# Attention: the next head's queries transposed in eight pieces, one in each tile, instead of twice at the change of heads

## The chip, the cores and the metric

The kernel runs on one core of a Trainium2 chip. The core has four engines that compute: TensorE (PE in the rows; PEld is its weight load), VectorE (DVE), ScalarE (ACT) and GpSimd (POOL). Each works through its own list of instructions in order, and they wait for each other through semaphores. TensorE writes its results to PSUM, a small memory of eight banks of 512 floats a partition; all else lies in SBUF.

The metric is the device time of one run in microseconds, as the median of several runs.

## What is computed

The whole kernel is a stack of layers on 1024 tokens of width 1024: a block with a Fourier mixer beside differential attention, a block with a short convolution, and a block with pooling and a convolved feed-forward net. The change concerns the attention alone. It has 4 heads, each with two halves m of 64 features; 1024 queries see 1280 keys (256 of a context, 1024 of their own):

```python
def diff_attention(q, k, v, lam):
    b, n = q.shape[:2]
    nblk = n // Q_BLOCK
    qb = q.reshape(b, nblk, Q_BLOCK, H_DIFF, 2, DH).swapaxes(0, 1)

    def one_block(qblk):
        s = jnp.einsum('bqhmd,bkhmd->bhmqk', qblk, k,
                       preferred_element_type=jnp.float32) * ATTN_SCALE
        p = jax.nn.softmax(s, axis=-1)
        a = p[:, :, 0] - lam * p[:, :, 1]
        return jnp.einsum('bhqk,bkhv->bqhv', a.astype(v.dtype), v)
```

## The kernel before

**Heads and tiles.** Attention goes head by head, and in a head by 8 tiles t of 128 queries. For each tile and half, TensorE multiplies the queries with all 1280 keys (`scores`, L1183, 6 matmuls into three banks; `score[0]` lies in banks 0 to 2, `score[1]` in banks 3 to 5). VectorE takes the maximum of each row (`peaks`, L1494), ScalarE the exponentials with their sum (`exps`, L853). VectorE joins both halves to one weight matrix `mixed`: `combine` (L1500) computes the factor and mixes the first 512 keys, `combine_rest` (L1521) the other 768. TensorE transposes `mixed` in three rounds of 4, 4 and 2 blocks of 128 keys (`turn`, L1199), all through one bank, `MIX_BANK` 6; the rounds are copied out to `mixed_t` one by one, the first by VectorE (`turn_out`, L1525), the second and third by ScalarE (`turn_out`, L862). Round 2 uses only the first half of that bank. TensorE then multiplies with the values (`values`, L1215, into bank 7), and ScalarE scales the result (`finish`, L871).

**What sets the order.** The order on each engine is written out by hand. On TensorE `tile_step` (L1229) does, for tile t: scores of half 0, round 1 of tile t - 2, scores of half 1, round 2 of t - 2, its values, and round 0 of t - 1. VectorE's `tile_step` (L1535) does maximum of half 0, `combine` of t - 1, maximum of half 1, `combine_rest` of t - 1, and the copy of its round 0. ScalarE's `tiles` (L886) does the copies of rounds 1 and 2 of t - 2, both exponentials of t, and `finish` of t - 2. `tiles` runs this for t = 2 to 7; tiles 0 and 1 of the next head belong to the code of the head change. Heads 0 to 2 run in a loop with the head change at its end, so there are three of these; the last head stands behind the loop.

**The head change.** A score product needs queries and keys with the features on the partitions, so both are transposed when a head begins: `turn_k` (L1170, 10 transposes for each half, into the place of that half's scores) and `turn_q` (L1177, 8 for each half, into the same place after the keys have been read). Products run as sums of high and low parts. ScalarE writes the high part (`high_k` L486, `high_q` L490, which also applies the scale), VectorE the low part (`low_k` L495, `low_q` L500, for the queries on 64 partitions). GpSimd copies the next head's columns twice beside each other ahead of that (L966). So at a change the new head's first scores wait for keys of both halves, then for queries.

Of the kernel before, what the change touches and what calls it, by code (L numbers as in the profile page):

```python
# [14 lines left out]
ALU = mybir.AluOpType  # L15
ACT = mybir.ActivationFunctionType
# [4 lines left out]
P = 128  # L21
D = 1024
KT = D // P
SEQ = 1024
# [32 lines left out]
def program(nc, a, out):  # L57
    ctx = ExitStack()
    with ctx:
# [430 lines left out]
        def high_q(act, h, m, src, q="q"):  # L490

            act.wait_ge(sem(q + "_turned"), h * 2 + m + 1)
            act.activation(q_turned[:, m, :], src, ACT.Copy, scale=ATTN_SCALE).then_inc(sem(q + "_high"), 1)
# [6 lines left out]
        def low_q(dve, h, m, src, q="q"):  # L500

            dve.wait_ge(sem(q + "_high"), h * 2 + m + 1)
            upper = q_turned[DH:P, m, :]
            dve.scalar_tensor_tensor(out=upper, in0=src[DH:P, :], scalar=ATTN_SCALE, in1=upper.bitcast(F32),
                                     op0=ALU.mult, op1=ALU.subtract).then_inc(sem(q + "_low"), 1)
# [18 lines left out]
        credited += [x + state for x in "kq" for state in ("_twice", "_turned", "_high", "_low")]  # L524
# [33 lines left out]
        def even_projections():  # L558
            with ExitStack() as st:
# [53 lines left out]
                with nc.Block(name="even_in") as block:  # L613
# [93 lines left out]
                    def _(act):  # L707
# [154 lines left out]
                        def turn_out(h, t, i):  # L862
# [6 lines left out]
                               .then_inc(sem(f"mix_copied{i}"), 1)  # L869

# [50 lines left out]
                        with act.Fori(0, HEADS - 1) as h:  # L921
                            tiles(h)
                            for m in range(2):
                                high_k(act, h + 1, m, score[m])
                            turn_out(h, L2, 1)
                            high_q(act, h + 1, 0, score[0][:, 0:SEQ])
                            finish(h, L2 - 1)
                            turn_out(h, L2, 2)
                            high_q(act, h + 1, 1, score[1][:, 0:SEQ])
# [26 lines left out]
                    def _(pool):  # L956
# [9 lines left out]
                        with pool.Fori(1, HEADS) as h:  # L966
                            for name, dst, src in (("k", k_head, k_nat), ("q", q_head, q_nat)):

                                pool.wait_ge(sem(name + "_turned"), h * 2)
# [8 lines left out]
                    def _(pe):  # L978
# [198 lines left out]
                        def turn_q(h, m):  # L1177
# [21 lines left out]
                        def turn(h, t, i):  # L1199
# [2501 lines left out]
```

## Time and profile before

| | us |
|---|---|
| median of 3 runs | 1808.62 |
| lowest and highest run | 1808.35, 1814.71 |
| span of the profiled execution, first to last instruction | 1803.4 |
| TensorE busy | 1742.9 (97%) |
| VectorE busy | 1212.7 (67%) |
| ScalarE busy | 800.6 (44%) |
| GpSimd busy | 759.5 (42%) |

The profile is of one execution; of its own time the page gives the span alone, and the median of the runs lies 5.2 us above it. The rows below come from views of its trace. In a timeline each row is an instruction, or a merged group of equal ones, with its start in us from the beginning of the span, its length, engine, source line, operation, what it writes and reads, and the shape; behind it in brackets stands the idle time of the engine just before, and what ended that. Lengths of neighbours overlap a little, since an engine starts the next instruction before the last has fully ended; the step from start to start is therefore what an engine needs for one.

### The profile page before, as it was taken

The numbers are of one execution on the slowest core, as the hardware profiler recorded it, in microseconds if no ns is written. First come the engines' busy times: TensorE is split into PE (matmuls) and PEld (weight loads), VectorE is DVE, ScalarE is ACT, GpSimd is POOL, SyncE is SP. The second block draws the span as 40 slices with busy tenths as digits, with TensorE's granted clock in tenths as the row PEclk, the third lists the DMA queues.
The fourth block names the chain that finished last, engine by engine and source line by source line (L and its number), as shares of the span: only waits on it lengthen the run. The fifth ranks groups of instructions, "written<-read, shape, count | busy, mean of one in ns | idle before, by whom it ended". The sixth has DMA issues, their size and how long they took to land.

```text
span 1803.4 us, 22828 instructions
## 1 busy us (share of the span) xinstructions
PE 1742.9 (97%) x8677; PEld 1461.8 (81%) x8677; DVE 1212.7 (67%) x1390; ACT 800.6 (44%) x1253; POOL 759.5 (42%) x450
## 2 busy tenths in 40 slices
PE   6999999989998899999999999999999999999999
PEld 4788887888888688788888889978888888878887
DVE  3734799578898616854545743786666667689865
ACT  3522222667677325533333432754435444444443
POOL 2332422000001142466666520548999999810000
PEclk8999999999999999999999999999999999999999
DMA  9567123000000731222221611303232232286433
GB/s 358 204 216 238 48 83 117 4 24 1 0 0 1 245 106 47 59 82 59 60 81 59 198 59 47 117 24 106 82 93 83 72 92 82 85 329 223 147 122 123
DMA packets 165385, 188.32 MB, mean 104 GB/s; under 512 B 9454, under 2 KB 117543, under 8 KB 165159
## 3 DMA queue, kind: packets, MB, share of 16 engines
q1 hardware_dynamic: 165287, 187.00, 31.7%
q8 instruction: 64, 1.05, 0.2%
q14 instruction: 34, 0.28, 0.1%
HBM read 152.37 MB, written 34.60 MB: 104 GB/s over the span
## 4 chain that ended last, share of the span: by engine, by line
PE 53%; DVE 4%; ACT 2%; issue 1%; DMA 1%; SPq 0%; ACTq 0%; DVEq 0%
PE ps L3217 20%; PE ps L2225 15%; PE ps L3268 10%; PE ps L2285 5%; PE ps L3568 1%; PE ps L3230 1%; DVE cv_lo_p L132 1%; DVE up_lo_p L132 1%; DVE residual L2147 0%; ACT residual L3404 0%; PE ps L3234 0%; DVE residual L3126 0%; DMA w_raw<-in_ffn_w_out 0%; ACT cv_hi_p L129 0%; ACT residual L1964 0%
## 5 line engine op out<-in xcount | busy, mean ns | idle before, releaser
L3217 PE MATMUL ps<-up_hi_p,st_hi_p 128*128 128x512 f32 x560 | 218.7, 391 | 2.9 <-ACT residual L2935 2.9
L3217 PE MATMUL ps<-up_lo_p,st_hi_p 128*128 128x512 f32 x560 | 218.5, 390 | 0.0
L3217 PE MATMUL ps<-up_hi_p,st_lo_p 128*128 128x512 f32 x560 | 218.3, 390 | 0.0
L3268 PE MATMUL ps<-down_ring 128*128 128x512 f32 x924 | 210.9, 390 | 2.8 <-DVE down_ring L132 2.6
L3268 PEld LDWEIGHTS ps<-down_ring 128*128 128x128 f32 x924 | 173.0, 188 | 40.5 <-issue 4.0
L132 POOL TENSOR_TENSOR in_lo<-in_raw,in_hi 128x512 fp32r<-128x512 f32 (+1 forms) x54 | 96.9, 1803 | 215.5 <-ACT in_hi L129 215.5
L2225 PE MATMUL ps<-cv_hi_p,cv_st_hi_p 128*128 128x512 f32 x392 | 153.2, 391 | 2.7 <-ACT residual L1943 2.7
L2225 PE MATMUL ps<-cv_hi_p,cv_st_lo_p 128*128 128x512 f32 x392 | 153.0, 390 | 0.0
L2225 PE MATMUL ps<-cv_lo_p,cv_st_hi_p 128*128 128x512 f32 x392 | 153.0, 390 | 0.0
L2067 DVE TENSOR_TENSOR residual<-ps,residual 128x512 f32<-128x512 f32 x70 | 48.3, 691 | 120.0 <-PE ps L2225 120.0
L132 POOL TENSOR_TENSOR st_lo_p<-up_raw,st_hi_p 128x512 fp32r<-128x512 f32 x68 | 101.7, 1499 | 64.4 <-ACT st_hi_p L129 64.4
L3217 PEld LDWEIGHTS ps<-up_hi_p,st_hi_p 128*128 128x128 f32 x560 | 105.5, 188 | 25.4 <-issue 3.3
L3217 PEld LDWEIGHTS ps<-up_lo_p,st_hi_p 128*128 128x128 f32 x560 | 105.6, 189 | 21.9
L3217 PEld LDWEIGHTS ps<-up_hi_p,st_lo_p 128*128 128x128 f32 x560 | 105.6, 189 | 21.9
L3068 DVE TENSOR_TENSOR residual<-ps,residual 128x512 f32<-128x512 f32 x100 | 68.4, 686 | 69.5 <-PE ps L3217 69.2
L1497 DVE TENSOR_REDUCE neg_peak<-ps 128x1 f32<-128x1280 f32 x64 | 95.2, 1487 | 9.8 <-PE ps L1195 8.6
L983 PE MATMUL ps<-in_hi,h_hi 128*128 128x512 f32 x256 | 99.8, 390 | 1.6 <-issue 0.9
L983 PE MATMUL ps<-in_hi,h_lo 128*128 128x512 f32 x256 | 99.6, 389 | 0.0
L983 PE MATMUL ps<-in_lo,h_hi 128*128 128x512 f32 x256 | 99.6, 389 | 0.0
L859 ACT ACTIVATE prob<-ps,neg_peak 128x1280 f32<-128x1280 f32 x64 | 84.9, 1326 | 29.5 <-DVE neg_peak L1497 29.2
L3087 DVE SCALAR_TENSOR_TENSOR residual<-residual,cols 128x1023 f32<-128x1023 f32 x44 | 72.5, 1648 | 35.8 <-ACT residual L2949 29.8
L132 POOL TENSOR_TENSOR cv_st_lo_p<-cv_raw,cv_st_hi_p 128x512 fp32r<-128x512 f32 x50 | 74.7, 1501 | 51.8 <-ACT cv_st_hi_p L129 51.7
(396 smaller groups left out, 4232.4 us busy)
## 6 DMA issues: line engine op xcount, KB each, us to landing
up_raw<-in_ffn_w_in SPq DMA_DIRECT2D x44, 512.0 KB, 5.0
w_raw<-in_ffn_w_out SPq DMA_DIRECT2D x66, 256.0 KB, 2.8
cv_raw<-in_odd_w_in SPq DMA_DIRECT2D x32, 512.0 KB, 5.5
in_raw<-in_even_w_in SPq DMA_DIRECT2D x48, 256.0 KB, 3.9
y_scratch<-residual SPq DMA_DIRECT2D x22, 512.0 KB, 2.6
ada_raw<-in_ada_w SPq DMA_DIRECT2D x16, 512.0 KB, 9.1
square<-in_ada_w SPq DMA_DIRECT2D x16, 512.0 KB, 4.3
rest_odd<-in_ada_w SPq DMA_DIRECT2D x16, 512.0 KB, 4.4
```

The lines of the kernel that those rows point to most:

```text
L132: return eng.tensor_tensor(dst, src, high.bitcast(F32), ALU.subtract).then_inc(done, 1)
L859: act.activation(prob[:, t % 2, m, :], place(h, t, m), ACT.Exp, bias=neg_peak[:, t, m:m + 1], accum_out=total[:, t, m:m + 1]).then_inc(sem ...
L983: last = pe.matmul(ps[:, bank, :], x[:, k, r * P:(r + 1) * P], w[:, n % RING, :], start=(k == 0 and x is x_hi and w is in_hi), stop=(k == ...
L1497: dve.tensor_reduce(neg_peak[:, t, m:m + 1], place(h, t, m), AX_X, ALU.max, negate=True)\
L2067: dve.tensor_tensor(dst, ps[:, bank(g, p), :], base, ALU.add).then_inc(sem(name), 1)
L2225: last = pe.matmul(out, w[a_], x[b_], start=(first and a_ == 0 and b_ == 0), stop=(stop and a_ == 1), skip_group_check=skip)
L2285: last = pe.matmul(ps[:, 2 * (d % 4) + c, :], w[a_], x[k][:, c * BANK:(c + 1) * BANK], start=(k == 0 and a_ == 0 and x is y_hi), stop=(k = ...
L3068: dve.tensor_tensor(dst, ps[:, bank(j, p), :], base, ALU.add).then_inc(sem(name), 1)
L3087: dve.scalar_tensor_tensor(out=y[:, 1:SEQ], in0=x[:, 0:SEQ - 1], scalar=col(FFN_TAP1, first + j), in1=y[:, 1:SEQ], op0=ALU.mult, op1=ALU.a ...
L3217: last = pe.matmul(ps[:, bank(j, p), :], w[p][:, kk * P:(kk + 1) * P], x[p][:, kk, :], start=(first and w is st_hi and x is up_hi), stop=( ...
L3230: pe.matmul(ps[:, plain_bank(j, kind, side), :], part[FIRST_SLOT[j][kind, half]][:, ks], x_hi, start=(kk == 0 and half == 0 and part is st ...
L3268: last = pe.matmul(ps[:, 4 * (i % 2) + m, :], slot[:, s, m * P:(m + 1) * P], slot[:, x, :], start=(k == 0 and s == 0 and x == 2 and DOWN[i ...
```

## The change

The queries of head h + 1 are no longer transposed at the head change. They go in eight pieces, each of two tiles of one half (256 queries), one in every tile of head h. `q_piece(p)` gives the place of a piece: it is transposed into the second half of `MIX_BANK`, and written to the part of `q_turned` whose queries have been scored already. On TensorE the two transposes stand ahead of round 2 in `turn`; on ScalarE the high part follows the copy of round 2; on VectorE the low part stands between the second maximum and `combine_rest`. Round 0 of the next tile overwrites the whole bank and so waits for the low part (`q_low`). The scores of every second tile wait for their piece. GpSimd copies the queries of the next head once all eight pieces of the head before it are transposed. At the head change the order is new on all three engines: `combine` stands between the low parts of the two key halves, and the values of tile 6 lie between turns and scores.

```diff
         def low_q(dve, h, p):
+            dst, src = q_piece(p)
+            dve.wait_ge(sem("q_high"), h * PIECES + p + 1)
+            upper = dst[DH:P, :]
...
+        PIECES = 8
+        def q_piece(p):
+            b = p // 2 * 2 * P
+            return q_turned[:, p % 2, b:b + 2 * P], ps[:, MIX_BANK, 2 * P:4 * P]
+        def high_q(act, h, p):
+            dst, src = q_piece(p)
+            act.wait_ge(sem("q_turned"), h * PIECES + p + 1)
+            act.activation(dst, src, ACT.Copy, scale=ATTN_SCALE).then_inc(sem("q_high"), 1)
...
+                            if i == LAST and not isinstance(h, int):
+                                high_q(act, h + 1, t)
...
-                            for m in range(2):
-                                high_k(act, h + 1, m, score[m])
+                            high_k(act, h + 1, 0, score[0])
+                            finish(h, L2 - 1)
                             turn_out(h, L2, 1)
-                            high_q(act, h + 1, 0, score[0][:, 0:SEQ])
-                            finish(h, L2 - 1)
+                            high_k(act, h + 1, 1, score[1])
                             turn_out(h, L2, 2)
-                            high_q(act, h + 1, 1, score[1][:, 0:SEQ])
...
-                                pool.wait_ge(sem(name + "_turned"), h * 2)
+                                pool.wait_ge(sem(name + "_turned"), h * (2 if name == "k" else PIECES))
...
-                            pe.wait_ge(sem("k_low"), h * 2 + m + 1)
-                            pe.wait_ge(sem("q_twice"), h * 2 + m + 1)
-                            turn_rows(pe, score[m], q_head[:, m], RT).then_inc(sem("q_turned"), 1)
+                        def turn_q(h, p):
+                            pe.wait_ge(sem("q_twice"), h * 2 + p % 2 + 1)
+                            for i in range(2):
+                                last = pe.transpose(q_piece(p)[1][:, i * P:(i + 1) * P],
+                                                    q_head[:, p % 2, p // 2 * 2 + i, :, :].rearrange("p a d -> p (a d)"), ident[:, :])
+                            last.then_inc(sem("q_turned"), 1)
...
+                            if t % 2 == 0:
+                                pe.wait_ge(sem("q_low"), h * PIECES + t + m + 1)
                             if t == 0:
-                                pe.wait_ge(sem("q_low"), h * 2 + m + 1)
+                                pe.wait_ge(sem("k_low"), h * 2 + m + 1)
...
                                 pe.wait_ge(sem(f"mix_copied{LAST}"), n + CREDIT)
+                                if t == 0 or not isinstance(h, int):
+                                    pe.wait_ge(sem("q_low"), (h + 1) * PIECES + t)
...
+                            if i == LAST and not isinstance(h, int):
+                                turn_q(h + 1, t)
...
                             turn(h, L2, 1)
-                            turn_q(h + 1, 0)
+                            values(h, L2, 0)
                             turn(h, L2, 2)
-                            turn_q(h + 1, 1)
-                            for m in range(2):
-                                scores(h + 1, 0, m)
-                            for i in range(3):
-                                values(h, L2, i)
+                            values(h, L2, 1)
+                            scores(h + 1, 0, 0)
+                            values(h, L2, 2)
+                            scores(h + 1, 0, 1)
...
                             peaks(h, t, 1)
+                            if t >= 2 and not isinstance(h, int):
+                                low_q(dve, h + 1, t - 2)
+                            if t == 1:
+                                low_q(dve, h, L1)
...
-                            for m in range(2):
-                                low_k(dve, h + 1, m, score[m])
-                            for m in range(2):
-                                low_q(dve, h + 1, m, score[m][:, 0:SEQ])
-                            tile_step(h + 1, 0, h, L1)
+                            low_k(dve, h + 1, 0, score[0])
+                            combine(h, L1)
+                            low_k(dve, h + 1, 1, score[1])
+                            low_q(dve, h + 1, L2)
+                            peaks(h + 1, 0, 0)
+                            combine_rest(L1)
+                            peaks(h + 1, 0, 1)
+                            turn_out(h, L1)
```

The lists of the engines show what moved. In these rows `ps` is PSUM, `ident` the unit matrix of a transpose, `mixed_t` the turned weights, `residual` in a values row the tensor that holds the values, and the names behind "waits" are semaphores. First TensorE in a tile of the loop, from round 2 to round 0 of the next tile; before:

```order
L1211 MATMUL ps<-ident,mixed 128x128 [waits mix_copied1]
L1211 MATMUL ps<-ident,mixed 128x128
L1223 MATMUL ps<-residual,mixed_t 128x128 [waits o_scaled,mix_copied0]
L1223 MATMUL ps<-residual,mixed_t 128x128 x3
L1223 MATMUL ps<-residual,mixed_t 128x128 [waits mix_copied1]
L1223 MATMUL ps<-residual,mixed_t 128x128 x3
L1223 MATMUL ps<-residual,mixed_t 128x128 [waits mix_copied2]
L1223 MATMUL ps<-residual,mixed_t 128x128
L1204 REGISTER_ALU
L1211 MATMUL ps<-ident,mixed 128x128 [waits mix_copied2,mixed]
```

and after:

```order
L1191 MATMUL ps<-ident,q_head 128x128 [waits q_twice,mix_copied1]
L1191 MATMUL ps<-ident,q_head 128x128
L1229 MATMUL ps<-ident,mixed 128x128 x2
L1241 MATMUL ps<-residual,mixed_t 128x128 [waits o_scaled,mix_copied0]
L1241 MATMUL ps<-residual,mixed_t 128x128 x3
L1241 MATMUL ps<-residual,mixed_t 128x128 [waits mix_copied1]
L1241 MATMUL ps<-residual,mixed_t 128x128 x3
L1241 MATMUL ps<-residual,mixed_t 128x128 [waits mix_copied2]
L1241 MATMUL ps<-residual,mixed_t 128x128
L1221 REGISTER_ALU [waits mix_copied2,mixed]
L1229 MATMUL ps<-ident,mixed 128x128 [waits q_low]
```

Two transposes of `q_head` now stand ahead of round 2 and take over its wait, and round 0 (the last row) has a third wait, `q_low`. Next VectorE in the same tile; before, from the first maximum to the copy of round 0:

```order
L1497 TENSOR_REDUCE neg_peak<-ps 128x1 [waits scored0]
L1505 RECIPROCAL inverse<-total 128x2 [waits exped1,exped0]
L1507 SCALAR_TENSOR_TENSOR weight<-total,neg_lam,inverse 128x1 [waits inverted]
L1517 SCALAR_TENSOR_TENSOR mixed<-prob,weight 128x512 [waits mix_turned2,weighed]
L1497 TENSOR_REDUCE neg_peak<-ps 128x1 [waits scored1]
L1517 SCALAR_TENSOR_TENSOR mixed<-prob,weight 128x768
L1532 COPY mixed_t<-ps 128x512 [waits o_done,mix_turned0]
```

and after, from the factor on:

```order
L1524 SCALAR_TENSOR_TENSOR weight<-total,neg_lam,inverse 128x1 [waits inverted]
L1534 SCALAR_TENSOR_TENSOR mixed<-prob,weight 128x512 [waits mix_turned2,weighed]
L1514 TENSOR_REDUCE neg_peak<-ps 128x1 [waits scored1]
L511 REGISTER_ALU
L513 SCALAR_TENSOR_TENSOR q_turned<-ps,q_turned 64x256 [waits q_high]
L1534 SCALAR_TENSOR_TENSOR mixed<-prob,weight 128x768
L1549 COPY mixed_t<-ps 128x512 [waits o_done,mix_turned0]
```

A low part of 64 x 256 stands between the second maximum and the rest of the mix. Last VectorE at the head change, from the low part of the first key half to the copy of round 0 of the last tile; before:

```order
L497 TENSOR_TENSOR k_turned<-ps,k_turned 128x1280 [waits k_high]
L496 REGISTER_ALU
L497 TENSOR_TENSOR k_turned<-ps,k_turned 128x1280 [waits k_high]
L504 SCALAR_TENSOR_TENSOR q_turned<-ps,q_turned 64x1024 [waits q_high] x2
L1496 ISA
L1497 TENSOR_REDUCE neg_peak<-ps 128x1 [waits scored0]
L1505 RECIPROCAL inverse<-total 128x2 [waits exped1,exped0]
L1507 SCALAR_TENSOR_TENSOR weight<-total,neg_lam,inverse 128x1 [waits inverted]
L1517 SCALAR_TENSOR_TENSOR mixed<-prob,weight 128x512 [waits mix_turned2,weighed]
L1497 TENSOR_REDUCE neg_peak<-ps 128x1 [waits scored1]
L1517 SCALAR_TENSOR_TENSOR mixed<-prob,weight 128x768
L1532 COPY mixed_t<-ps 128x512 [waits o_done,mix_turned0]
```

and after:

```order
L505 TENSOR_TENSOR k_turned<-ps,k_turned 128x1280 [waits k_high]
L1522 RECIPROCAL inverse<-total 128x2 [waits exped1,exped0]
L1524 SCALAR_TENSOR_TENSOR weight<-total,neg_lam,inverse 128x1 [waits inverted]
L1534 SCALAR_TENSOR_TENSOR mixed<-prob,weight 128x512 [waits mix_turned2,weighed]
L504 REGISTER_ALU
L505 TENSOR_TENSOR k_turned<-ps,k_turned 128x1280 [waits k_high]
L511 REGISTER_ALU
L513 SCALAR_TENSOR_TENSOR q_turned<-ps,q_turned 64x256 [waits q_high]
L1514 TENSOR_REDUCE neg_peak<-ps 128x1 [waits scored0]
L1534 SCALAR_TENSOR_TENSOR mixed<-prob,weight 128x768
L1514 TENSOR_REDUCE neg_peak<-ps 128x1 [waits scored1]
L1549 COPY mixed_t<-ps 128x512 [waits o_done,mix_turned0]
```

The two low parts of 64 x 1024 are gone, one of 64 x 256 is there, and `combine` (reciprocal, weight, first mix) has moved up between the two key halves.

## Rows read from the trace of the kernel before

**Rows 1.** Busy us by stretch: length, PE, PEld, DVE, ACT, POOL (instructions), clock, DMA share, GB/s.

```profile
376.90:412.83 35.93, 35.78 (x252) 33.16 (x253) 31.75 (x42) 24.10 (x50) 0.00 (x0) 0.96 0.00 1
...
432.42:467.18 34.76, 34.56 (x255) 31.92 (x254) 32.73 (x43) 25.75 (x55) 0.00 (x0) 1.00 0.00 0
467.18:486.77 19.59, 16.33 (x122) 14.50 (x121) 16.40 (x19) 12.95 (x23) 4.48 (x4) 1.00 0.00 0
```

**Rows 2.** Timeline of TensorE in one tile of the second head.

```profile
455.54 1.41 PE L1195 MATMUL ps<-k_turned,q_turned 128*128 128x512 f32 x6
...
457.14 1.41 PE L1195 MATMUL ps<-k_turned,q_turned 128*128 128x512 f32 x6
458.39 0.38 PE L1211 MATMUL ps<-ident,mixed 128*128 128x128 f32 x2
458.61 2.40 PE L1223 MATMUL ps<-residual,mixed_t 128*128 x20
460.84 0.60 PE L1211 MATMUL ps<-ident,mixed 128*128 128x128 f32 x4
461.19 1.40 PE L1195 MATMUL ps<-k_turned,q_turned 128*128 128x512 f32 x6
462.67 0.63 PE L1211 MATMUL ps<-ident,mixed 128*128 128x128 f32 x4
```

**Rows 3.** Timeline of VectorE in the same tile.

```profile
456.99 1.49 DVE L1497 TENSOR_REDUCE neg_peak<-ps 128x1 f32<-128x1280 f32 x1 [0.38 <-PE ps L1195]
458.40 0.15 DVE L1505 RECIPROCAL inverse<-total 128x2 f32<-128x2 f32 x1
...
459.51 1.48 DVE L1497 TENSOR_REDUCE neg_peak<-ps 128x1 f32<-128x1280 f32 x1
460.91 1.01 DVE L1517 SCALAR_TENSOR_TENSOR mixed<-prob,weight 128x768 f32<-128x768 f32 x1
461.83 0.68 DVE L1532 COPY mixed_t<-ps 128x512 f32<-128x512 f32 x1
```

**Rows 4.** Timeline of ScalarE in the same tile.

```profile
457.42 0.60 ACT L867 ACTIVATE mixed_t<-ps 128x512 f32<-128x512 f32 x1 [0.28 <-PE ps L1211]
458.81 0.38 ACT L867 ACTIVATE mixed_t<-ps 128x256 f32<-128x256 f32 x1 [0.79 <-PE ps L1211]
...
461.03 1.33 ACT L859 ACTIVATE prob<-ps,neg_peak 128x1280 f32<-128x1280 f32 x1 [0.53 <-DVE neg_peak L1497]
```

**Rows 5.** Timeline of TensorE at the second head change and its end.

```profile
467.18 2.35 PE L470 MATMUL ps<-ident,k_head 128*128 128x128 f32 x20
...
476.56 1.42 PE L1195 MATMUL ps<-k_turned,q_turned 128*128 128x512 f32 x6 [0.34 <-DVE q_turned L504]
...
486.77 1.41 PE L1195 MATMUL ps<-k_turned,q_turned 128*128 128x512 f32 x6
```

**Rows 6.** Timeline of ScalarE at the second head change.

```profile
468.48 2.37 ACT L488 ACTIVATE k_turned<-ps 128x1280 fp32r<-128x1280 f32 x2 [0.38 <-PE ps L470]
...
473.34 0.36 ACT L876 ACTIVATE fq<-ps,inverse 128x128 f32 x1
...
473.93 0.39 ACT L867 ACTIVATE mixed_t<-ps 128x256 f32<-128x256 f32 x1
...
478.06 1.33 ACT L859 ACTIVATE prob<-ps,neg_peak 128x1280 f32<-128x1280 f32 x1 [2.82 <-DVE neg_peak L1497]
```

**Rows 7.** Timeline of VectorE at the second head change.

```profile
469.74 2.89 DVE L497 TENSOR_TENSOR k_turned<-ps,k_turned 128x1280 fp32r<-128x1280 f32 x2 [1.57 <-ACT k_turned L488]
...
475.27 1.23 DVE L504 SCALAR_TENSOR_TENSOR q_turned<-ps,q_turned 64x1024 fp32r<-64x1024 f32 x1 [0.57 <-ACT q_turned L493]
476.53 1.49 DVE L1497 TENSOR_REDUCE neg_peak<-ps 128x1 f32<-128x1280 f32 x1
```

**Rows 8.** Timelines of ScalarE and TensorE before the loop: exponentials, scores behind them.

```profile
369.68 1.33 ACT L859 ACTIVATE prob<-ps,neg_peak 128x1280 f32<-128x1280 f32 x1 [2.55 <-DVE neg_peak L1497]
...
371.15 1.19 PE L1195 MATMUL ps<-k_turned,q_turned 128*128 128x512 f32 x4 [0.37 <-ACT prob L859]
```

More of the change, by code:

```diff
@@ L488, in high_k @@
             act.activation(k_turned[:, m, 0, :], src, ACT.Copy).then_inc(sem(k + "_high"), 1)
-        def high_q(act, h, m, src, q="q"):
-            act.wait_ge(sem(q + "_turned"), h * 2 + m + 1)
-            act.activation(q_turned[:, m, :], src, ACT.Copy, scale=ATTN_SCALE).then_inc(sem(q + "_high"), 1)
+        PIECES = 8
[6 more added lines that the diff above has]
+            act.activation(dst, src, ACT.Copy, scale=ATTN_SCALE).then_inc(sem("q_high"), 1)
         def low_k(dve, h, m, src, k="k"):
@@ L498, in low_k, with low_q @@
                .then_inc(sem(k + "_low"), 1)
-        def low_q(dve, h, m, src, q="q"):
-            dve.wait_ge(sem(q + "_high"), h * 2 + m + 1)
-            upper = q_turned[DH:P, m, :]
+        def low_q(dve, h, p):
+            dst, src = q_piece(p)
+            dve.wait_ge(sem("q_high"), h * PIECES + p + 1)
+            upper = dst[DH:P, :]
             dve.scalar_tensor_tensor(out=upper, in0=src[DH:P, :], scalar=ATTN_SCALE, in1=upper.bitcast(F32),
-                                     op0=ALU.mult, op1=ALU.subtract).then_inc(sem(q + "_low"), 1)
+                                     op0=ALU.mult, op1=ALU.subtract).then_inc(sem("q_low"), 1)
         w_out_even = a["even_w_out"].rearrange("e (k p) n -> p (e k) n", p=P)
@@ L522, in program @@
         credited = ["mixed", "mixed_rest", f"mix_turned{LAST}", f"mix_copied{LAST}", "o_done", "o_scaled"]
-        credited += [x + state for x in "kq" for state in ("_twice", "_turned", "_high", "_low")]
+        credited += ["k" + state for state in ("_twice", "_turned", "_high", "_low")] + ["q_twice"]
+        credited_pieces = ["q_turned", "q_high", "q_low"]
         L1, L2 = RT - 1, RT - 2
@@ L1175, in turn_k @@
                             turn_rows(pe, score[m], k_head[:, m], KEYT).then_inc(sem("k_turned"), 1)
-                        def turn_q(h, m):
-                            pe.wait_ge(sem("k_low"), h * 2 + m + 1)
-                            pe.wait_ge(sem("q_twice"), h * 2 + m + 1)
-                            turn_rows(pe, score[m], q_head[:, m], RT).then_inc(sem("q_turned"), 1)
+                        def turn_q(h, p):
[4 more added lines that the diff above has]
+                            last.then_inc(sem("q_turned"), 1)
                         def scores(h, t, m):
                             n = h * RT + t
+                            if t % 2 == 0:
+                                pe.wait_ge(sem("q_low"), h * PIECES + t + m + 1)
                             if t == 0:
-                                pe.wait_ge(sem("q_low"), h * 2 + m + 1)
+                                pe.wait_ge(sem("k_low"), h * 2 + m + 1)
                             elif place(h, t, m) is score[m]:
@@ L1548, in _ @@
                             dve.sem_inc(sem(name), CREDIT)
+                        for name in credited_pieces:
+                            dve.sem_inc(sem(name), PIECES)
                         dve.tensor_scalar(subln_gain[:, :], col(SUBLN, 0), 1.0 - LAMBDA_INIT, None, ALU.mult)
```

## The prediction, made before the changed kernel ran

> **What bounds the kernel now.** I read the table by stretches first [rows 1]. Attention is a loop over heads: six tiles of one kind (a stretch from the third tile's scores to the turning of the next head's keys), then a head change. In the second head's tiles TensorE is busy 34.56 of 34.76 us and VectorE 32.73; in the head change behind it TensorE is busy only 16.33 of 19.59 us. The third head repeats these two rows to 0.02 us and all three head changes take 19.59; the first head's tiles take 35.93, at a mean granted clock of 0.96 (1.00 is 2.4 GHz). So 18 tiles are nearly full, and three head changes hold some 3.3 us of idle TensorE each. The change takes work out of the second kind of stretch and puts it into the first. No weight or DMA is involved: the DMA share is 0.00 in both.
>
> Next the rows of one tile. TensorE's own work takes 5.65 us, from one tile's scores at 455.54 to the next's at 461.19 [rows 2]. The mean pace is 34.76 / 6 = 5.79. What adds the difference is a ring through VectorE: scores, maximum, mix, copy of the turned block, and the next tile's second turn, which at 462.67 starts 0.23 later than 461.19 + 1.25 would allow; 1.25 is the step from 457.14 to 458.39. VectorE goes through its list almost without a gap: 456.99, 458.40, 459.51, 460.91, 461.83 [rows 3]. So TensorE is first in the tiles and VectorE stands 0.1 to 0.2 us behind it. ScalarE has air: it waits 0.79 ahead of its 256-wide copy [rows 4] and is busy 25.75 of 34.76 us.
>
> **The head change: what is removed.** Before, the queries of the next head wait for both key halves and then pass through transposes, ScalarE and VectorE, twice: the second low part starts at 475.27, that is 8.09 behind the turning of the keys at 467.18 (called X), ends at 476.50, and the scores that wait for it start 0.06 later, at 476.56 [rows 5, 7]. The third tile's scores come at 486.77 = X + 19.59. After the change only keys stand there, and one piece of 256 queries. I put the new order on VectorE together from the rows:
> - key high part of half 0 at X + 1.30 (468.48), its low part 1.26 later at X + 2.56 (469.74) [rows 5 to 7];
> - the low part takes 2.89 / 2 = 1.45, to X + 4.01 [rows 7]; then `combine` of the last tile, 458.40 to 459.51 = 1.11 [rows 3], to X + 5.12;
> - low part of half 1, 1.45, to X + 6.57. Its high part is there: ScalarE now does half 0 (2.37 / 2 = 1.19), `finish` (0.59, 473.34 to 473.93), a 512-wide copy (0.60) and half 1, so that starts at X + 3.68 and serves VectorE at X + 4.94 [rows 4, 6];
> - the piece's low part, 0.35 of VectorE's time (priced below), to X + 6.92; maximum of the new head's tile 0, step 1.40 (459.51 to 460.91), to X + 8.32; rest of the mix, step 0.92 (460.91 to 461.83), to X + 9.24: there the second maximum starts [rows 3];
> - its exponentials 1.53 later (476.53 to 478.06), X + 10.77 [rows 6, 7], and the second scores of tile 1, which overwrite that place, 1.47 behind these (369.68 to 371.15), X + 12.24 [rows 8];
> - from there to the third tile's scores, 457.14 to 461.19 = 4.05, and 0.22 for two more transposes (458.39 to 458.61): X + 16.51 [rows 2].
>
> The values of the last tiles and the turns lie beside this chain. So a head change gets 19.59 - 16.51 = 3.08 shorter, three of them **9.2 us**. The credit at the start, the new loop registers and GpSimd's copy of the next queries cost nothing here: that copy now waits for the eighth piece, in the second tile of the new head, and the first piece that needs it comes a tile, some 5 us, later, while GpSimd's four copies of keys and queries together take 4.48 us there [rows 1]. The scores of every second tile wait for a piece too, but for one that was done tiles before.
>
> **The tiles: what is added.** Each tile gets two transposes on TensorE, a 256-wide copy on ScalarE, a low part of 64 x 256 on VectorE, and one new wait: the first turn of the next mixed tile overwrites the whole bank, so it waits until VectorE has read the piece. Behind that turn in TensorE's queue stand the next tile's scores.
> - Transposes: 0.22 us. TensorE alone would then need 5.65 + 0.22 = 5.87.
> - The 256-wide copy: 0.38 [rows 4], on ScalarE's idle time. It is the cover of the next item: ready at most 0.22 + 0.42 + 0.38 + 0.38 behind 458.39, the transposes, the way to ScalarE (458.81) and two copies, which is 4.25 behind the tile's scores, while VectorE asks for it 1.45 + 3.92 = 5.37 behind them: 1.1 us of room [rows 2 to 4].
> - The low part: no row has this size. 1024 columns take 1.23 [rows 7] and a 512-wide copy from the same memory 0.68 [rows 3]; the line through both gives 0.41 at 256. Bounds: a quarter of 1.23, 0.31, and the whole 0.68. I take 0.41, since it is the same instruction at a lesser width; neighbours overlap by some 0.07 (1.48 long, step 1.40), so 0.35 of VectorE's time.
> - The new wait closes a ring inside each single tile: scores to maximum 1.45 (455.54 to 456.99), maximum to the slot behind the second maximum 3.92 (456.99 to 460.91), low part 0.41, 0.06 to TensorE, and 0.35 from the turn to the next scores (460.84 to 461.19) [rows 2, 3, 5, 7]: **6.19 us** a tile against 5.79. It is longer than TensorE's 5.87, so it decides, and TensorE stands still some 0.3 us ahead of each first turn.
>
> 18 tiles x (6.19 - 5.79) = **7.2 us** lost. With the bounds: 0.31 gives 6.09 and 5.4 us; 0.68, and 0.16 to TensorE as behind the copy (461.83 + 0.68 to 462.67), gives 6.56 and 13.9 us.
>
> **The sum.** +7.2 - 9.2 = -2.0 us; with the bounds of the low part -3.8 to +4.7. The profiled span of 1803.4 becomes 1801.4. The median of the runs, 1808.62, lies 5.2 above that span, and nothing outside attention changes: 1806.6. A difference of 0.5%, 9.0 us, is about what a measurement of this kernel can tell from no change.
>
> **The skill against the rows.** VectorE is busy 32.73 of 34.76 us in the tiles, 94%, and 16.40 of 19.59, 84%, in the head change [rows 1]. The Trainium skill (Perfetto Trace Analysis, Optimizing Scalar/DVE Operations) says that where these engines are not saturated but cause bubbles elsewhere, breaking instructions up may let work end sooner; by that rule the tiles hide the pieces, and the whole gain would stay. The rows bear out the first half at the head change and not in the tiles. The Trainium skill (VectorE: DVE Perf Modes, the TRN2 errata) also speaks against pieces: it asks for operands of 512 elements or more, because each instruction pays a fixed cost. The two rows of the low part and the copy leave 0.13 us of fixed cost [rows 3, 7], 2.3 us over the 18 further instructions of three heads; the ring loses more than that, because it holds the whole instruction and its wait.
>
> **The rivals.**
> - *The tiles hide the pieces.* If the maximum comes early enough for the low part to be done before TensorE gets to the first turn, a tile costs 5.87 at most: 18 x 0.08 = 1.4, net -7.8, 1800.8; with nothing lost in the tiles -9.2, 1799.4. For it: VectorE has gaps of 0.38 in every second tile [rows 3]. Against it: that gap lies ahead of the first maximum, which waits for the scores, and cannot be used by what follows. 0.15.
> - *The high part comes late, and the kernel is slower.* ScalarE's queue sets the low part's start, and VectorE stands there with the rest of the mix, the block's copy and the next maximum behind it. It decides once the high part is more than 1.1 us later than worked out. If it falls behind one exponential, whose place is free again 1.47 after its start [rows 8], it is 0.37 too late, and 18 x 0.37 = 6.7 turns -2.0 into +4.7, 1813.3; a second such step gives far more than 9 us. For it: ScalarE's exponentials start 0.38 + 0.22 later than now and have only 0.53 us of idle ahead of the second one [rows 4]. Against it: the order puts the piece ahead of them. 0.13.
> - *The head change is not shortened*, since the keys' second half, later on ScalarE than now by 1.2 us, takes the place of the queries as what comes last. If half of the 3.08 is lost so, the sum is +2.6, 1811.2. Against it: 0.18 us of room at X + 4.94, after which each 0.1 us costs 0.3 in all. 0.07.
>
> **How the numbers follow.** My forecast has 0.65, the rivals 0.15, 0.13 and 0.07. The range takes in the forecast's own 1804.8 to 1813.3, the second and the third rival as priced, and goes halfway from 1804.8 to the first rival's 1800.8: 1802.5 to 1814.0. Outside lie most of the first rival and the worse half of the second, not quite 0.2. Faster by over 0.5% needs tiles that cost nothing, a third of the first rival: 0.06. Slower by over 0.5% needs two steps of lateness, or the upper bound of the low part with a lost head change: 0.08. The rest, 0.86, is within 0.5%.
>
> **What would show it.** In the changed kernel's trace: 24 low parts of 64 x 256 of about 0.41 us and 24 high parts of about 0.38; the step from scores to scores 6.2 us in every tile, no longer 5.65 and 5.9 in turn; idle TensorE of about 0.3 ahead of each first turn, released by the low part; X to the third tile's scores 16.5. If the low part waits for ScalarE in the tiles, the second rival is right; if TensorE shows no idle time ahead of the first turn, the first. A granted clock below 1.00 in a head change would also prove me wrong: in the first head's tiles, at 0.96, the stretch is 1.17 longer [rows 1].

## The result and the profile after

The changed kernel takes 1814.91 us (median of 20 runs, 1809.72 to 1821.22), the kernel before, run beside it, 1811.70 (20 runs, 1806.73 to 1815.11). The ratio is 1.0024, with a 95% interval of 1.0013 to 1.0034: a quarter of a per cent slower, less than the 0.5% that I had set as a difference, but not the 2 us faster that I had forecast, and 0.9 us above the upper end of the range. The profiled run of it took 1818.99 us, with a span of 1817.2.

The runs of the changed kernel spread with their mean granted clock: five with 0.990 average 1811.1 us, four with 0.983 average 1818.9. The traced run is one of these four. So the argument below goes by stretches of the trace at a clock of 1.00 wherever there are any.

The table by stretches of the changed kernel: start and end, length, busy us of PE, PEld, DVE, ACT and POOL, granted clock, DMA share, GB/s. Tiles and head changes alternate, cut as in [rows 1] (from the third tile's scores to the turning of the next keys, and from there to the next third tile's scores).

```profile
379.36:419.24 39.88, 39.19 (x264) 35.12 (x265) 35.98 (x48) 25.83 (x56) 0.00 (x0) 0.94 0.00 1
419.24:437.86 18.62, 16.36 (x110) 14.61 (x109) 16.03 (x19) 10.97 (x23) 4.47 (x4) 0.91 0.00 1
437.86:476.19 38.33, 37.53 (x268) 33.48 (x266) 36.28 (x49) 27.33 (x61) 0.00 (x0) 1.00 0.00 0
476.19:493.58 17.39, 14.99 (x110) 13.30 (x109) 15.72 (x19) 10.96 (x23) 4.47 (x4) 1.00 0.00 0
493.58:531.90 38.32, 37.53 (x268) 33.47 (x266) 36.28 (x49) 27.32 (x61) 0.00 (x0) 1.00 0.00 0
531.90:548.70 16.80, 14.80 (x111) 13.24 (x109) 15.13 (x19) 10.98 (x23) 0.00 (x0) 1.00 0.00 0
```

Against [rows 1] the tiles of the three heads lose 3.95, 3.57 and 3.57 us, 11.1 in all, where I had 7.2. The head changes win 0.97, 2.20 and 2.79, 6.0 in all, where I had 9.2. That is +5.1 us instead of -2.0. Some 1.2 of the 5.1 us belong to a lower clock in the first change of this one run (see below); without them it is 3.9. The medians lie 3.2 us apart, and the interval of the ratio stands for 2.4 to 6.2 us. The three changes should have been alike, and are not.

One tile of the third head, on TensorE and VectorE:

```profile
499.96 1.41 PE L1209 MATMUL ps<-k_turned,q_turned 128*128 128x512 f32 x6
...
501.40 1.49 DVE L1514 TENSOR_REDUCE neg_peak<-ps 128x1 f32<-128x1280 f32 x1
...
503.93 1.49 DVE L1514 TENSOR_REDUCE neg_peak<-ps 128x1 f32<-128x1280 f32 x1
503.95 0.38 ACT L501 ACTIVATE q_turned<-ps 128x256 fp32r<-128x256 f32 x1
...
505.44 0.43 DVE L513 SCALAR_TENSOR_TENSOR q_turned<-ps,q_turned 64x256 fp32r<-64x256 f32 x1
...
505.90 1.02 DVE L1534 SCALAR_TENSOR_TENSOR mixed<-prob,weight 128x768 f32<-128x768 f32 x1
505.93 0.42 PEld L1229 LDWEIGHTS ps<-ident,mixed 128*128 128x128 f32 x4 [0.25 <-DVE q_turned L513]
505.93 0.66 PE L1229 MATMUL ps<-ident,mixed 128*128 128x128 f32 x4
506.31 1.23 PEld L1209 LDWEIGHTS ps<-k_turned,q_turned 128*128 128x128 f32 x6
506.34 1.40 PE L1209 MATMUL ps<-k_turned,q_turned 128*128 128x512 f32 x6
```

This is the ring that I had drawn, at 6.38 us from scores to scores instead of 6.19: TensorE stands still ahead of the first turn, and the low part lets it go. The low parts of all heads in the view of their line (count, then shortest, median and longest ns; who waited, us and times):

```profile
L513 DVE SCALAR_TENSOR_TENSOR q_turned<-ps,q_turned x24: 427/427/428, 386.0 to 547.5; 64x256 fp32r<-64x256 f32 x24
...
  PEld ps L1229: 4.8, 17
  PE ps L1229: 0.9, 3
```

The steps that I had taken from [rows 3] are what differs: from the second maximum to the next instruction 1.51 us (503.93 to 505.44), not 1.40, and the low part is followed after 0.46 (505.90), though it is 0.43 long. VectorE's neighbours do not overlap here.

### The profile page after: what moved, and what is told of

It is laid out like the page before. It is cut to its first block, busy times and chain, and to the rows that moved or that the text cites. A ratio compares the mean times of both kernels' runs of the same rounds, so it can differ in the third digit from the quotient of the medians.

```text
span 1817.2 us, 22965 instructions
## 1 busy us (share of the span) xinstructions
PE 1757.8 (97%) x8677; PEld 1473.6 (81%) x8677; DVE 1223.8 (67%) x1408; ACT 799.4 (44%) x1271; POOL 759.7 (42%) x450
## 4 chain that ended last, share of the span: by engine, by line
PE 53%; DVE 4%; ACT 2%; issue 1%; DMA 1%; SPq 0%; ACTq 0%; DVEq 0%
PE ps L3243 20%; PE ps L2251 14%; PE ps L3294 10%; PE ps L2311 5%; PE ps L3594 1%; PE ps L3256 1%; DVE cv_lo_p L132 1%; DVE up_lo_p L132 1%; DVE residual L2173 0%; ACT residual L3430 0%; PE ps L3260 0%; DVE residual L3152 0%; DMA w_raw<-in_ffn_w_out 0%; ACT cv_hi_p L129 0%; ACT residual L1990 0%
## 5 line engine op out<-in xcount | busy, mean ns | idle before, releaser
L1209 PE MATMUL ps<-k_turned,q_turned 128*128 128x512 f32 (+1 forms) x384 | 92.8, 378 | 5.2 <-ACT prob L869 4.8
```

Of the source, the lines that this page charges most:

```text
L1209: last = pe.matmul(place(h, t, m)[:, b:e], q_turned[:, m, t * P:(t + 1) * P], k_turned[:, m, part, b:e], start=(part == 0), stop=(part == 1))
```

## The experiments

Each kernel is the changed one with one edit. The lengths of the stretches, with the kernel before on top; the ratio is to the kernel before on the same chip, with its 95% interval:

| kernel | tiles of heads 0, 1, 2 | head changes | sum | median | ratio |
|---|---|---|---|---|---|
| before | 35.93, 34.76, 34.75 | 19.59, 19.59, 19.59 | 164.21 | | |
| changed | 39.88, 38.33, 38.32 | 18.62, 17.39, 16.80 | 169.34 | 1814.91 | 1.0024 (1.0013 to 1.0034) |
| e1 | 38.65, 37.51, 37.51 | 17.02, 17.02, 16.56 | 164.27 | 1809.20 | 0.9995 (0.9984 to 1.0007) |
| e2 | 39.42, 38.29, 38.32 | 16.81, 16.81, 16.80 | 166.45 | 1814.18 | 1.0019 (1.0006 to 1.0032) |
| e3 | 39.22, 38.65, 38.68 | 16.55, 16.54, 16.55 | 166.19 | 1811.30 | 0.9996 (0.9984 to 1.0008) |
| e4 | 37.53, 35.43, 35.39 | 16.68, 16.69, 16.56 | 158.28 | 1803.75 | 0.9962 (0.9943 to 0.9980) |
| e5 | 39.20, 37.52, 37.52 | 16.54, 16.55, 16.55 | 163.88 | 1809.96 | 1.0001 (0.9989 to 1.0013) |
| e6 | 37.52, 35.48, 35.44 | 16.55, 16.57, 16.54 | 158.10 | 1802.44 | 0.9957 (0.9943 to 0.9970) |

The first head's tiles have a granted clock of 0.94 to 0.96 in every kernel, the one before included; every other stretch of the table has 1.00, but for the first head change of the changed kernel.

### e1: the low part on the other half of the partitions

```diff
-            upper = dst[DH:P, :]
-            dve.scalar_tensor_tensor(out=upper, in0=src[DH:P, :], scalar=ATTN_SCALE, in1=upper.bitcast(F32),
+            first = dst[0:DH, :]
+            dve.scalar_tensor_tensor(out=first, in0=src[0:DH, :], scalar=ATTN_SCALE, in1=first.bitcast(F32),
```

> The low part of a queries' piece is subtracted on partitions 0 to 63 instead of 64 to 127; the keys stand on both halves, so the scores are the same sums, and nothing else is changed. Theory A (VectorE gives up its overlap with the instruction before because this one starts at another partition): the step from the second maximum to the low part falls from 1.51 to about 1.40 us, the low part stays 0.43 us, six tiles of a head (from the third tile's scores to the turn of the next keys) take 37.6 to 37.8 us instead of 38.33, the third head change 16.5 instead of 16.80: about 2.9 us less than the changed kernel in all. Rival B (the overlap is lost for another reason: the width of 64 partitions, the operation that works in place, or the wait on ScalarE's high part): steps and stretches stay, 1.51, 38.3 and 16.8, and so does the time. Rival C (the low part is late because it waits for the high part): it stays too, and the low part's row names ScalarE as what ended the idle time.

VectorE in a tile of the second head:

```profile
444.14 1.48 DVE L1514 TENSOR_REDUCE neg_peak<-ps 128x1 f32<-128x1280 f32 x1
445.54 0.41 DVE L513 SCALAR_TENSOR_TENSOR q_turned<-ps,q_turned 64x256 fp32r<-64x256 f32 x1
445.87 1.00 DVE L1534 SCALAR_TENSOR_TENSOR mixed<-prob,weight 128x768 f32<-128x768 f32 x1
```

The step ahead of the low part is 1.40 again, the one behind it 0.33 instead of 0.46, and the low part itself 0.41 instead of 0.43. Six tiles lose 0.82 us, the third head change 0.24: theory A, and by somewhat more than I had expected in the tiles. Width, operation and waits are as they were, so it is the start partition that cost the overlap. Where the clock is full this gives 3 x 0.82 + 2 x 0.37 + 0.24 = 3.4 us; the sum falls by 5.1 because the first head and its change also ran at a higher clock than in the changed kernel's trace (0.96 and 1.00, against 0.94 and 0.91). The sum of the stretches is then that of the kernel before, and so is the time. In the Trainium skill (VectorE: DVE Perf Modes, Two Vector instructions with no wait between them) an instruction whose input or output starts in another group of 32 partitions than the last one in that memory did is held until every earlier Vector instruction has finished; the trace agrees, with 1.51 against 1.40 ahead of the low part and 0.46 against 0.33 behind it.

### e2: GpSimd copies the queries before the keys

```diff
-                            for name, dst, src in (("k", k_head, k_nat), ("q", q_head, q_nat)):
+                            for name, dst, src in (("q", q_head, q_nat), ("k", k_head, k_nat)):
```

What led to it is this piece of the changed kernel's second head change, VectorE and GpSimd:

```profile
478.71 2.45 POOL L981 COPY k_head<-residual 128x1280 f32 x2 [41.30 <-PE ps L470]
478.75 1.49 DVE L505 TENSOR_TENSOR k_turned<-ps,k_turned 128x1280 fp32r<-128x1280 f32 x1 [1.34 <-ACT k_turned L488]
...
480.35 0.81 DVE L1524 SCALAR_TENSOR_TENSOR weight<-total,neg_lam,inverse 128x1 f32<-128x1 f32 x1
```

The weight, one column wide, takes 0.81 us and ends at 481.16, exactly when GpSimd's two copies end (478.71 + 2.45). In the third change, which has no copy, it takes 0.22.

> GpSimd copies the next head's queries first and its keys behind them, where the changed kernel copies the keys first. Theory A (the two long weights of the head changes, 0.82 and 0.81 us, are VectorE held off the SBUF by GpSimd's copy of the keys): no copy of GpSimd lies under combine's weight any more, it takes 0.22 us in all three changes, and the second head change falls from 17.39 to 16.8 us, the first by as much from what it is at the granted clock of its run; about 1.2 us in all, with the tiles as before at 38.3. Rival B (the weight waits for something else that comes at that time, the exponentials or a semaphore): 0.8 us stays in the first two changes. Rival C (the copies go on under mixes and maxima of the next tiles instead and take the same time there): the weight is 0.22 but the tiles that follow grow by as much, and the time stays.

The weight of the same head change in e2:

```profile
475.53 0.22 DVE L1524 SCALAR_TENSOR_TENSOR weight<-total,neg_lam,inverse 128x1 f32<-128x1 f32 x1
```

And its table by stretches, the first two head changes:

```profile
416.27:433.08 16.81, 14.79 (x110) 13.23 (x109) 15.14 (x19) 10.98 (x23) 2.45 (x3) 1.00 0.00 1
...
471.37:488.18 16.81, 14.82 (x111) 13.24 (x109) 15.14 (x19) 10.99 (x23) 2.46 (x3) 1.00 0.00 0
```

All three changes are now alike, and the tiles behind them (38.29, 38.32) do not pay for it: theory A. The 0.58 us of the second change were GpSimd's copy. The ratio, 1.0019, can't be told from the changed kernel's 1.0024: this edit is shown by the stretches, not by the time. The Trainium skill (SBUF — State Buffer, Who interferes with whom) says that a VectorE instruction with two inputs in SBUF contends with a GpSimd instruction that reads SBUF, and that the pair of ports which they share is an exclusive lock. The trace agrees: the weight has two such inputs; the low part of the keys at 478.75 has one, lies under the same copy, and is as long as ever (1.49). What rival C feared falls to GpSimd, where nothing waits for it: its two copies of the keys now run into the last mix of the change (at 487.40, 1.15 us; 1.13 in the changed kernel) and take 3.18 instead of 2.45 (at 487.69).

### e3: the low part on GpSimd

```diff
 def high_q(act, h, p):
...
             act.activation(dst, src, ACT.Copy, scale=ATTN_SCALE).then_inc(sem("q_high"), 1)
+            act.wait_ge(sem("q_low"), h * PIECES + p)
+            act.activation(q_third[0:DH, :], src[0:DH, :], ACT.Copy, scale=ATTN_SCALE).then_inc(sem("q_spared"), 1)
 def low_q(dve, h, p):
...
-            dve.wait_ge(sem("q_high"), h * PIECES + p + 1)
+            dve.wait_ge(sem("q_spared"), h * PIECES + p + 1)
...
+            dve.tensor_tensor(first, q_third[0:DH, :], first.bitcast(F32), ALU.subtract).then_inc(sem("q_low"), 1)
...
+                        with pool.Fori(1, HEADS - 1) as h:
+                            lows(h)
+                            for m in range(2):
+                                twice("q", q_head, q_nat, h + 1, m)
+                        lows(HEADS - 1)
...
```

`lows` calls `low_q` with GpSimd for the eight pieces, with a copy of the keys behind each of the first two. The first turn waits for `q_spared`.

> VectorE does no low part of a piece: ScalarE makes a second scaled copy of half the piece beside the high part, GpSimd subtracts the two, and the next turn of the mixed probabilities waits for ScalarE's second copy alone. Theory A (a tile of the changed kernel is the length of VectorE's own chain plus the turn, so that what leaves VectorE leaves the tile): six tiles take 34.8 to 35.4 us instead of 38.33, near the 34.76 of the kernel before, and the head changes 15.9 to 16.8: 9 to 11 us less than the changed kernel, and 6 to 8 less than the one before. Rival B (ScalarE or TensorE is as late by then, so that the tile shrinks by less than what VectorE gives up): 36.5 to 38 us, with ScalarE as what ends TensorE's waits. Rival C (GpSimd's subtraction holds VectorE's mixes off the SBUF, as its copies hold the weight): the mixes grow by 0.2 to 0.4 us a tile, six tiles 36 to 37.7 us.

The tiles did not shrink: 38.65. VectorE's mixes and GpSimd's instructions in the first tiles of the second head:

```profile
434.21 3.34 DVE L1546 SCALAR_TENSOR_TENSOR mixed<-prob,weight 128x768 f32<-128x768 f32 x1
...
434.73 2.02 POOL L980 COPY q_head<-fq 128x1024 f32 x2
...
441.98 2.25 DVE L1546 SCALAR_TENSOR_TENSOR mixed<-prob,weight 128x768 f32<-128x768 f32 x1
...
442.17 1.25 POOL L980 COPY k_head<-residual 128x1280 f32 x1
```

A mix of 1.01 us becomes 3.34 and 2.25 where a copy of GpSimd lies under it, and 2.31 in the tile after these (at 448.66); each ends 0.80 or 0.81 behind the copy. In the tiles without a copy the pace was 5.86 to 5.92 us (first maxima at 457.82, 463.68 and 469.60). None of the three expectations says that: C had the right mechanism, but in the tiles without a copy GpSimd's subtraction (0.73 us) lies under a maximum, and it was the copies, now behind the subtractions in GpSimd's queue, that hit the mixes.

### e4: without the low part

The low part of the pieces is left out, and turns and scores wait for the high part.

```diff
-                            if t >= 2 and not isinstance(h, int):
-                                low_q(dve, h + 1, t - 2)
-                            if t == 1:
-                                low_q(dve, h, L1)
...
-                                    pe.wait_ge(sem("q_low"), (h + 1) * PIECES + t)
+                                    pe.wait_ge(sem("q_high"), (h + 1) * PIECES + t)
```

> The low part of the pieces is left out of heads 1 to 3 (the queries of these heads are then their rounded high part on both halves of the partitions); turns and scores wait for the high part instead. It shows what the low part costs a tile, all told. Theory A (VectorE's chain and the turn make the tile): six tiles fall from 38.33 to 34.8 to 35.2 us, 0.52 to 0.6 a tile, which is the low part's 0.43, its lost overlap of 0.11 and up to 0.06 of TensorE's restart, and the head change from 16.80 to 15.7 to 16.2. Rival B (TensorE's own work, with the piece's two turns in every tile, is the next to be late): six tiles stay above 36 us.

The table by stretches, tiles of the second and third head:

```profile
432.07:467.50 35.43, 35.43 (x268) 33.27 (x267) 32.79 (x43) 27.48 (x61) 0.00 (x0) 1.00 0.00 0
...
484.19:519.58 35.39, 35.39 (x268) 33.23 (x265) 32.75 (x43) 27.46 (x61) 0.00 (x0) 1.00 0.00 0
```

What this kernel computes is not the same, so it only prices the low part. TensorE is busy in all of the 35.43 us. A tile is 5.90 us of its own work, and VectorE has some 2.6 us to spare in six tiles. The length lies between the two theories: the low part costs a tile 0.48 us, and the rest of what the ring held for it (0.43, the 0.11 of overlap, and 0.06 of TensorE behind its stop, 0.60) is not won, because TensorE, with the piece's two transposes, comes next.

The third head change did not fall to 15.7 to 16.2: it takes 16.56, as in e1, where the low part is there. VectorE in it, the second key half and the first maximum:

```profile
524.66 1.48 DVE L505 TENSOR_TENSOR k_turned<-ps,k_turned 128x1280 fp32r<-128x1280 f32 x1
526.52 1.49 DVE L1514 TENSOR_REDUCE neg_peak<-ps 128x1 f32<-128x1280 f32 x1 [0.37 <-PE ps L1209]
```

The maximum now waits for TensorE's first scores. It starts 6.94 us behind the turning of the keys (519.58 to 526.52), and in e1 6.94 as well (525.97 to 532.91). So the low part's 0.4 us are not on the path of a change that takes 16.56: from there on the way to the first scores decides, and neither theory of this run had it.

### e5: e1 and e2 together

> The two edits that helped, together: the low part on partitions 0 to 63, and GpSimd's copies of the queries ahead of the keys. Theory A (they act on different steps, VectorE's lost overlap and GpSimd's copies under the weight, and so add up): six tiles 37.4 to 37.6 us where the clock is full, all three head changes 16.5 to 16.6, and from the third tile of head 0 to that of head 3 about 163.3 us, against 164.21 of the kernel before and 169.34 of the changed one: 0 to 2 us under the kernel before. Rival B (the overlap that is won only moves GpSimd's copies under other mixes): changes of 16.8 to 17.0 and 164 to 165 us.

The edits add up in the tiles, 37.52. The changes are 16.54 to 16.55, where the prediction had 16.51; in the second one the edits alone had won 0.37 (e1) and 0.58 (e2), and together they win 0.84 and not 0.95, since the first scores hold the maximum as in e4 (6.94 again, 471.04 to 477.98). The sum, 163.88, holds a first head of 39.20 at a clock of 0.94; with e1's 38.65 it would be 163.3. The time is that of the kernel before (1.0001): mended, the change is a draw.

### e6: GpSimd's copies under the maxima

e3, with GpSimd's loop in this order:

```diff
+                        with pool.Fori(1, HEADS) as h:
+                            for p in range(PIECES):
+                                if p < 4:
+                                    pool.wait_ge(sem("scored0"), (h - 1) * RT + p + 3)
+                                    twice(*(("q", q_head, q_nat), ("k", k_head, k_nat))[p // 2], h, p % 2)
+                                low_q(pool, h, p)
```

> The low part stays on GpSimd as in the run before it, and each of GpSimd's four copies of a head starts when the first scores of a tile are there, so that it lies under VectorE's maximum over the PSUM and not under a mix. Theory A (in that run the tiles with copies were held by the mix of 768 columns, 2.25 to 3.34 us instead of 1.01, and nothing else; the tiles without were 5.86 to 5.95): every mix takes 1.0 us, six tiles 35.2 to 35.8 us where the clock is full, changes 16.5 to 16.6, and 157 to 159 us from the third tile of head 0 to that of head 3: 5 to 7 us under the kernel before. TensorE's own work of 5.91 a tile is then what ends the tile, as where the low part was left out. Rival B (GpSimd's copy and VectorE's maximum hold each other too): the copies take over 1.4 us, the maxima grow beyond 1.49, six tiles 36.5 us or more. Rival C (ScalarE's second copy or the wait for GpSimd's subtraction is late): six tiles over 36 with ScalarE ahead of TensorE's waits.

A tile of the third head with a copy, VectorE and GpSimd:

```profile
491.34 1.49 DVE L1519 TENSOR_REDUCE neg_peak<-ps 128x1 f32<-128x1280 f32 x1 [0.41 <-PE ps L1214]
...
491.47 1.04 POOL L980 COPY q_head<-fq 128x1024 f32 x1 [2.25 <-PE ps L1214]
...
493.86 1.49 DVE L1519 TENSOR_REDUCE neg_peak<-ps 128x1 f32<-128x1280 f32 x1
...
494.36 0.72 POOL L516 TENSOR_TENSOR q_turned<-q_third,q_turned 64x256 fp32r<-64x256 f32 x1 [1.85 <-ACT q_third L504]
...
495.26 1.01 DVE L1539 SCALAR_TENSOR_TENSOR mixed<-prob,weight 128x768 f32<-128x768 f32 x1
```

The table by stretches, tiles of the second and third head:

```profile
431.90:467.38 35.48, 35.48 (x268) 33.27 (x266) 32.61 (x43) 28.38 (x67) 8.94 (x10) 1.00 0.00 0
...
483.95:519.39 35.44, 35.44 (x267) 33.24 (x266) 32.59 (x43) 28.38 (x67) 8.94 (x10) 1.00 0.00 0
```

In this tile copy and subtraction each lie under a maximum, and neither side is any longer for it: theory A. Not every mix takes 1.0 us, though: the first subtraction that follows a head change lies under a mix, which takes 1.38 us behind the first change and 1.41 behind the second (430.67 and 482.69). TensorE is busy in all of the 35.48 and 35.44 us all the same. The whole low part is computed, and the tiles are as short as where it was left out. The sum of the stretches is 6.1 us below the kernel before; the time is 1802.44 against 1809.32, 0.9957 (0.9943 to 0.9970). This version beats both kernels.

## Why the prediction was wrong, point by point

**The tile's ring: right in kind, two terms too small.** Predicted 1.45 + 3.92 + 0.41 + 0.06 + 0.35 = 6.19. Measured, from the tile above: 1.44, 4.04 (501.40 to 505.44), 0.43, 0.06, 0.41 (505.93 to 506.34), together 6.38. The 3.92 took the slot behind the second maximum from a mix, 1.40 behind it [rows 3]; the low part starts at another partition and gets its slot 0.11 later. The 0.35 was the step of a TensorE that had been running [rows 2]; behind a stop it takes 0.41, in e1 too (446.00 to 446.41). Over 18 tiles 0.19 is 3.4 of the 3.9 us that I was short; most of the rest is the first head at its lower clock. The 0.02 of the low part's own length was well within its bounds: I had worked out the size of the instruction with care, and not asked whether it may overlap.

**"Neighbours overlap by some 0.07" was the step that failed**, and a row in my own group said so: the low part of the kernel before is 1.23 long at 475.27, and the maximum behind it starts at 476.53 [rows 7], 1.26 later and not 1.16. The step is worth 0.11 of the ring's 0.19 us, 2.0 in 18 tiles, and 0.3 in each of three changes: 2.9 of the 7.1 us that I was off, more than any other term. I took the overlap from the pair in [rows 3] and did not look at the one with this very instruction.

**The head change: 16.80 where nothing disturbs it, not 16.51.** The same cause. The third change on VectorE:

```profile
536.98 1.48 DVE L505 TENSOR_TENSOR k_turned<-ps,k_turned 128x1280 fp32r<-128x1280 f32 x1
538.50 0.43 DVE L513 SCALAR_TENSOR_TENSOR q_turned<-ps,q_turned 64x256 fp32r<-64x256 f32 x1
538.95 1.49 DVE L1514 TENSOR_REDUCE neg_peak<-ps 128x1 f32<-128x1280 f32 x1
540.48 1.02 DVE L1534 SCALAR_TENSOR_TENSOR mixed<-prob,weight 128x768 f32<-128x768 f32 x1
```

The steps are 1.52, 0.45 and 1.53; I had 1.45, 0.35 and 1.40, together 0.30 less. The 1.53 stands between two instructions that both start at partition 0; e1 has 1.41 there (532.91 to 534.32), so it too comes from the low part ahead of them. With the low part on the first half the change takes 16.56 (e1). That this is so near to 16.51 is partly luck. I had put the values and turns of the last tiles beside the chain, and they are hardly so: my chain brings the first maximum at X + 6.92, and the first scores let it start at X + 6.94, with the low part or without it (e1, e4).

**GpSimd's copy of the keys was put at nothing, without a reason.** I had followed the copy of the queries, which the change moves, and not the copy of the keys, which stays where it was. What moved was the work under it: `combine` now stands between the two low parts of the keys, where the low parts and their waits had been. That is 0.58 us in each of two changes, 1.2 us, shown by e2. The copy of the queries did cost nothing, as I had written, though it lies under a mix (1.13 us instead of 1.02, at 492.81): the tile behind it takes 6.38 (493.58 to 499.96), as the others do.

**The first head change ran at a clock of 0.91** and took 1.2 us more than the second. Its rows on TensorE:

```profile
429.90 1.43 PE L1209 MATMUL ps<-k_turned,q_turned 128*128 128x512 f32 x6 [1.50 <-ACT prob L869]
431.59 1.07 PE L1229 MATMUL ps<-ident,mixed 128*128 128x128 f32 x4 [0.26 <-DVE mixed_t L1549]
432.35 2.50 PE L1209 MATMUL ps<-k_turned,q_turned 128*128 128x512 f32 x6
```

The last six matmuls of scores take 2.50 us there, where six take 1.40 to 1.44 elsewhere: from 432.35 to 434.40 the granted clock is 0.50, the lower level, 1.2 GHz, behind two waits of 1.50 and 0.26 us. I had named a clock below 1.00 as what would prove me wrong. The second change has the same two waits at 1.00 (the third 1.11 and 0.26), so the waits alone do not bring it about, and no other kernel's trace shows it in a head change; what brings it about, and why the first head's tiles run at 0.94 to 0.96 in all kernels, stays open.

**The sum.** Tiles 3.9 too little and head changes 3.3 too much won (0.3 x 3, 0.6 x 2, 1.2) make the 7.1 us between -2.0 and +5.1. The base was low as well: I took 1808.62, the median of three runs; 20 runs gave 1811.70. With that base the same working would have given 1809.7 and a range of 1805.6 to 1817.1, and the measured 1814.91 would lie inside it, while the direction would have been wrong as before. What was right: the last head, which turns no queries, is 23.30 us long against 23.29.

**The rivals.** That ScalarE's high part comes late did not happen: it ends at 504.33, 1.11 us before the low part starts, the 1.1 of room that I had worked out, and nobody waits for it in any of the 24 pieces. That the keys' second half takes the place of the queries did not happen either: its low part follows the mix without a gap (536.98). That the tiles hide the pieces is wrong for the change as it was made, but e4 and e6 reach it: 5.90 and 5.91 us a tile, where I had put TensorE's own work at 5.87.

## What to carry to other kernels

A small instruction in a ring costs its length plus whatever overlap it takes from its neighbours: look for a pair of rows with this very instruction in it, and start it at the partition at which its neighbours start. Before you price what leaves a chain, look for the path that comes next: without the low part the head change stayed at 16.56. Moving work between stretches also moves what lies under another engine's copies; list GpSimd's instructions in the new place even where they have not moved. And where one engine's ring decides a tile, giving its work to an idle engine helps only if that engine's accesses lie under instructions that do not exclude them: e3 and e6 differ only in the order of GpSimd's queue and in what starts its copies, and that is worth 8.1 us in the stretches.

## What the runs showed of the hardware

- Start partition: VectorE's step into an instruction that starts at partition 64 instead of 0 is 1.51 instead of 1.40 us, and the step out of it 0.46 instead of 0.33, at a length of 0.43 and 0.41. A step later can be longer too: 1.53 instead of 1.41 from the maximum behind such an instruction to the mix.
- GpSimd against VectorE: a one-column instruction with two SBUF inputs grew from 0.22 to 0.81 us, a 768-wide mix from 1.01 to 2.25 and 3.34, each under a copy of GpSimd, and such a mix to 1.41 under a subtraction; GpSimd's two copies of the keys grew from 2.45 to 3.18 where they ran into a mix; maxima over the PSUM (1.49) and low parts with one SBUF input (1.49) did not grow, nor did a copy under a maximum (1.04).
- TensorE behind a stop needs 0.41 us from a turn to the scores behind it, and 0.35 to 0.39 without one (e4, 445.10 to 445.45 and 450.98 to 451.37).
